# A transformer chain on one core: the sums of a double norm one tile later, and value projections in blocks of half the inputs by 512 columns

### What is the reference?

```python
x = rms_norm(h, final_norm)                 # end of the first block
h = rms_norm_2(x, g_mix)                    # norm of a norm: "mix2" in the kernel
qa, ka, va, qd, kd, vd = split(h @ w_in)    # vd: 512 columns
...
kv = rms_norm_2(mem, g_mem) @ w_ckv         # 2048 columns, the last 1024 are the values
...
x = x + square(relu(rms_norm_2(x, g_mlp) @ w_up)) @ w_down
return rms_norm_2(x, g_final)
```

### Which lines change?

The norm: the second squares of the double norm go to a buffer of their own (`sq2`), and for the norm that follows an MLP VectorE adds the squares of tile t - 1 behind the residual of tile t instead of adding those of tile t behind its own split. This holds for the norms behind all three MLPs ("kv", "mix2", "final2"); only "mix2" is double. The value projections: the two blocks of `vd` and the four of the memory's values are cut as 512 inputs by 512 columns instead of 1024 inputs by 256 columns; sums stay in PSUM over two blocks, and VectorE takes them out behind the second block only, in two instructions for `vd` and two for each pair of the memory's blocks.

```diff
+        sq2 = place("sq2", [P, S], at=XOFF + 2 * KB)
...
-        def square_of(name, t):
-            return rstd[:, :] if name == "mix0" and t % 2 == 0 else sq
+        def square_of(name, t, p):
+            if name == "mix0":
+                return rstd[:, :] if t % 2 == 0 else sq
+            return sq2[:, :] if p else sq
+
+        def square_free(k, name, t, p):
+            if name == "mix0":
+                return k["a0"] + t - 2
+            return k["a0"] + len(k["squares"]) * (t - 2) + p + 1 if t > 1 else 0
...
-                    wait(act, acc_ready, k["a0"] + m * (t - 1 - two) + p)
+                    wait(act, acc_ready, square_free(k, name, t, p))
...
+        def tensor_wide(pe, blk, half, a_hi, a_lo, tiles, first_bank, inner=None):
+            par = blk % 2
+            wide = lambda side, k: side[:, par, :, :].rearrange("p a b -> p (a b)")[:, S * k:S * k + S]
+            pe.wait_ge(split_ready, blk + 1)
+            for t in range(tiles):
+                if inner is not None and t == tiles // 2:
+                    inner()
+                if half == 0:
+                    pe.wait_ge(tile_free, 2 * blk + t + 1)
+                for k in range(4):
+                    mm = three(pe, ps[:, first_bank + t, :], a_hi[:, 4 * half + k, P * t:P * t + P], a_lo[:, 4 * half + k, P * t:P * t + P],
+                               wide(w_hi, k), wide(w_lo, k), half == 0 and k == 0, half == 1 and k == 3)
+                if half == 1 and (t + 1) % (tiles // 2) == 0:
+                    mm.then_inc(tile_done, 1)
+            if half == 0:
+                mm.then_inc(tile_done, 2)
...
+                if late > 0:
+                    vector_tile(dve, following, late - 1, splits=False)
                 if seven(slot + 1):
                     sums_and_lows(slot + 1)
...
                 if late >= 0:
-                    vector_tile(dve, following, late)
+                    vector_tile(dve, following, late, squares=False)
                     for t in range(late + 1, late + 4):
                         late_output(t)
-                        vector_tile(dve, following, t)
+                        vector_tile(dve, following, t - 1, splits=False)
+                        vector_tile(dve, following, t, squares=False)
+                if late == 4:
+                    vector_tile(dve, following, KT - 1, splits=False)
...
-            tensor_block_N(pe, b["in"] + 7, (b["in"] + 7) % 2, WHOLE)
+            tensor_wide(pe, b["in"] + 7, 0, h_hi, h_lo, QT, 0)
...
-            tensor_block_N(pe, b["in"] + 8, (b["in"] + 8) % 2, WHOLE, inner=second_scores)
+            tensor_wide(pe, b["in"] + 8, 1, h_hi, h_lo, QT, 0, inner=second_scores)
...
-            tensor_linear_N(pe, b["ckv"] + 4, 4, MEMORY)
+            for q in range(4):
+                tensor_wide(pe, b["ckv"] + 4 + q, q % 2, m_hi, m_lo, 2, 2 * (q // 2))
...
-            vector_linear(dve, b["in"] + 7, 1, to_N(dve, vd))
+            next_split(dve, "vector", b["in"] + 7, 0, 0)
+            dve.engine_nop().then_inc(tile_free, 2)
...
-            dve.wait_ge(tile_done, 2 * blk + 1)
-            to_N(dve, vd)(0, 1, 0, 2 * (blk % 2)).then_inc(tile_free, 1)
+            def wide_values(j):
+                dve.wait_ge(tile_done, 2 * blk + j + 1)
+                dve.tensor_tensor(vd[:, 2 * j:2 * j + 2, :], ps[:, 2 * j:2 * j + 2, :],
+                                  rcol[:, 2 * j:2 * j + 2].unsqueeze(2).broadcast_to([P, 2, S]), ALU.mult).then_inc(tile_free, 1)
+            wide_values(0)
             second()
-            dve.wait_ge(tile_done, 2 * blk + 2)
-            to_N(dve, vd)(0, 1, 1, 2 * (blk % 2) + 1).then_inc(tile_free, 1)
+            wide_values(1)
...
-            vector_linear(dve, b["ckv"] + 4, 4, memory_v)
+            for q in range(4):
+                blk = b["ckv"] + 4 + q
+                vector_split(dve, blk + 1, (blk + 1) % 2)
+                if q % 2 == 0:
+                    dve.engine_nop().then_inc(tile_free, 2)
+                for j in (0, 1) if q % 2 else ():
+                    dve.wait_ge(tile_done, 2 * blk + j + 1)
+                    dve.tensor_scalar(c_v[:, j, S * (q // 2):S * (q // 2) + S], ps[:, 2 * (q // 2) + j, :], rcol[:, j:j + 1], None,
+                                      ALU.mult).then_inc(tile_free, 1)
```

More of the change, by code:

```diff
@@ L297, in scalar_tile @@
             for p, (src, n, g, into) in enumerate(k["squares"] if squares else []):
-                two = name == "mix0"
                 if t > 0:
-                    wait(act, acc_ready, k["a0"] + m * (t - 1 - two) + p)
-                act.activation((into if t == 0 else square_of(name, t))[:, 0:n], src[:, t, :], ACT.Square,
+                    wait(act, acc_ready, square_free(k, name, t, p))
+                act.activation((into if t == 0 else square_of(name, t, p))[:, 0:n], src[:, t, :], ACT.Square,
                                scale=1.0 if g is None else g[:, t:t + 1]).then_inc(sq_ready, 1)
@@ L316, in vector_tile @@
                     wait(dve, acc_ready, k["a0"] + m * (t - 1) + p)
-                    dve.tensor_tensor(into[:, 0:n], into[:, 0:n], square_of(name, t)[:, 0:n], ALU.add).then_inc(acc_ready, 1)
-            if k["parts"] == "double" and t == KT - 1:
+                    dve.tensor_tensor(into[:, 0:n], into[:, 0:n], square_of(name, t, p)[:, 0:n], ALU.add).then_inc(acc_ready, 1)
+            if squares and k["parts"] == "double" and t == KT - 1:
                 dve.wait_ge(acc_ready, k["a1"] - 1)
@@ L2420, in _ @@
                           between={1: lambda dve: vector_root(dve, "cross")})
-            def memory_v(i, u, j, bank):
-                return dve.tensor_scalar(c_v[:, j, span(BLK * (2 * i + u), BLK)], ps[:, bank, 0:BLK], rcol[:, j:j + 1], None, ALU.mult)
-            vector_linear(dve, b["ckv"] + 4, 4, memory_v)
+            for q in range(4):
[7 more added lines that the diff above has]
+                                      ALU.mult).then_inc(tile_free, 1)
             vector_linear(dve, b["cq"], 4, to_T(dve, c_q), between=vector_cross(dve))
@@ L2494, in constants, with wide_blocks @@
     return c
+def wide_blocks(w):
+    return [np.ascontiguousarray(w[S * half:S * half + S, S * c:S * c + S].reshape(4, P, S).transpose(1, 0, 2)).reshape(P, KT, BLK)
+            for c in range(w.shape[1] // S) for half in (0, 1)]
 def layout(i):
@@ L2507, in layout @@
     win = weight_blocks(i["w_in_2"][0])
-    blocks += [win[3], win[5], win[4], win[6], win[0], win[1], win[2], win[7], win[8]]
-    blocks += weight_blocks(i["w_out_2"][0]) + weight_blocks(i["w_ckv_2"][0]) + weight_blocks(i["w_cq_2"][0])
+    blocks += [win[3], win[5], win[4], win[6], win[0], win[1], win[2]] + wide_blocks(i["w_in_2"][0][:, 7 * BLK:])
+    blocks += weight_blocks(i["w_out_2"][0]) + weight_blocks(i["w_ckv_2"][0][:, :D]) + wide_blocks(i["w_ckv_2"][0][:, D:]) + weight_blocks(i["w_cq_2"][0])
     blocks += weight_blocks(i["w_co_2"][0]) + mlp_blocks(i["w_up_2"][0], i["w_down_2"][0])
```

### What did one profiled run look like?

The page is one execution under the profiler, slowest core; times in us unless marked ns, Lnnn a source line. Parts: engine busy times, 40 slices in busy tenths (PEclk is TensorE's granted clock), DMA queues, the critical chain, the costliest instruction groups (busy, mean ns, idle before and its releaser), DMA issues.

```text
span 2046.0 us, 28876 instructions
## 1 busy us (share of the span) xinstructions
PE 1973.9 (96%) x11806; PEld 1677.5 (82%) x11806; DVE 1374.7 (67%) x1856; ACT 855.3 (42%) x1252; POOL 243.1 (12%) x315
## 2 busy tenths in 40 slices
PE   7999999999999889999999999898799999999998
PEld 6876789999988766778899998687689778989896
DVE  5347586777764777756777776678775347677774
ACT  4226453333432316654433343475652235333432
POOL 1010000000003205530000000064600200000001
PEclk9999999999999989999999999899999999999998
DMA  5220123233234430002223323131034113223231
GB/s 196 103 83 1 62 86 105 99 104 103 91 108 131 146 101 2 2 22 103 86 101 103 103 87 120 67 103 52 24 122 150 57 62 103 104 83 118 89 103 62
DMA packets 30012, 181.37 MB, mean 89 GB/s; under 512 B 4736, under 2 KB 5888, under 8 KB 9408
## 3 DMA queue, kind: packets, MB, share of 16 engines
q1 hardware_dynamic: 27072, 172.22, 24.8%
q0 software_dynamic: 1952, 6.03, 1.0%
q10 hardware_dynamic: 864, 1.36, 0.2%
HBM read 172.78 MB, written 2.10 MB: 85 GB/s over the span
## 4 chain that ended last, share of the span: by engine, by line
PE 88%; DVE 6%; ACT 3%; issue 2%; POOL 1%; DMA 0%; POOLq 0%; ACTq 0%; DVEq 0%
PE ps L519 25%; PE ps L520 25%; PE ps L521 25%; PE ps L1700 2%; PE ps L1736 2%; PE ps L1717 2%; PE ps L1053 1%; PE ps L1039 1%; DVE w_lo L505 1%; ACT leftT L1104 1%; DVE f_probs L1534 1%; PE ps L1202 1%; PE ps L1180 1%; ACT w_hi L500 1%; DVE x_res L466 0%
## 5 line engine op out<-in xcount | busy, mean ns | idle before, releaser
L519 PE MATMUL ps<-o_hi,w_hi 128*128 128x512 f32 x1024 | 401.4, 392 | 6.8 <-DVE o_lo L1284 2.5
L520 PE MATMUL ps<-o_lo,w_hi 128*128 128x512 f32 x1024 | 399.5, 390 | 0.0
L521 PE MATMUL ps<-o_hi,w_lo 128*128 128x512 f32 x1024 | 398.9, 390 | 0.0
L500 ACT ACTIVATE w_hi<-w_raw 128x2048 fp32r<-128x2048 f32 x120 | 229.6, 1913 | 371.1 <-PE ps L521 365.1
L519 PE MATMUL ps<-h_hi,w_hi 128*128 128x512 f32 (+1 forms) x960 | 346.5, 361 | 19.5 <-DVE h_lo L310 15.9
L521 PE MATMUL ps<-h_hi,w_lo 128*128 128x512 f32 (+1 forms) x960 | 342.8, 357 | 0.0
L520 PE MATMUL ps<-h_lo,w_hi 128*128 128x512 f32 (+1 forms) x960 | 342.7, 357 | 0.0
L505 DVE TENSOR_TENSOR w_lo<-w_raw,w_hi 128x2048 fp32r<-128x2048 f32 x120 | 278.4, 2320 | 69.7 <-ACT w_hi L500 69.5
L519 PEld LDWEIGHTS ps<-o_hi,w_hi 128*128 128x128 f32 x1024 | 192.8, 188 | 47.7 <-DVE o_lo L1284 3.3
L521 PEld LDWEIGHTS ps<-o_hi,w_lo 128*128 128x128 f32 x1024 | 192.6, 188 | 40.5
L520 PEld LDWEIGHTS ps<-o_lo,w_hi 128*128 128x128 f32 x1024 | 192.9, 188 | 38.3 <-issue 0.2
(11 more groups left out here) (350 smaller groups left out, 3521.3 us busy)
## 6 DMA issues: line engine op xcount, KB each, us to landing
w_raw<-in_wstream SPq DMA_DIRECT2D x159, 1024.0 KB, 4.8
x_res<-in_xT SPq DMA_DIRECT2D x4, 512.0 KB, 4.7
e_cmp<-kv_nat POOLq DMA_DIRECT2D x8, 128.0 KB, 6.6
k_slc<-kv_nat POOLq DMA_DIRECT2D x8, 128.0 KB, 2.7
k_win<-kv_nat POOLq DMA_DIRECT2D x8, 128.0 KB, 7.0
mem_in<-in_memT POOLq DMA_DIRECT2D x1, 1024.0 KB, 5.1
out_T<-x_res SPq DMA_DIRECT2D x4, 256.0 KB, 2.2
out_T<-x_res ACTq DMA_DIRECT2D x4, 256.0 KB, 2.8
```

What stands on the lines that cost most here:

```text
L500: act.activation(w_hi[:, par, :, :], w_raw[:, par, :, :], ACT.Copy).then_inc(hi_ready, 1)
L519: pe.matmul(o, l_hi, r_hi, start=first, stop=False)
L520: pe.matmul(o, l_hi, r_lo, start=False, stop=False)
L521: return pe.matmul(o, l_lo, r_hi, start=False, stop=last)
```

### How fast was the old version?

| | |
|---|---|
| median of 3 runs | 2044.99 us |
| profiled execution, its own time | 2047.82 us |
| its span | 2046.0 us |
| TensorE (PE) busy | 1973.9 us, 96% |
| VectorE (DVE) busy | 1374.7 us, 67% |
| ScalarE (ACT) busy | 855.3 us, 42% |
| TensorE on the chain that ended last | 88% |
| VectorE on it | 6% |
| mean granted clock of TensorE | 0.986 of full |

### What was predicted before the run?

TensorE was taken to bound the kernel nearly everywhere, but not at the double norm, where it waits for `h_lo`. Terms: -4.2 - 0.8 - 1.3 + 0.7 - 0.4 = about -6 us, giving 2039.2 us, range 2036.6 to 2041.8.

### Faster or slower?

About level: a run takes 0.44% less time than it did.

The changed kernel takes 2036.64 us (median of 5 runs, 2035.85 to 2036.77) against 2044.99 us (2044.14 to 2047.91), a ratio of 0.9956 with a 95% interval of 0.9942 to 0.9969: 9.0 us faster by the ratio, 8.4 us by the medians. Faster by over 0.2%, as forecast, but by more than the 5.8 us predicted.

The account below looks back on a forecast made before the run.

Parts of the forecast that it names:

- The norm brings the last `h_lo` 4.2 us forward: Double norm: 2.8 us a tile instead of 4.22, over three tiles behind tile 4, brings the last `h_lo` 4.2 us forward.
- The tiles are late because one square buffer goes to and fro: Double norm: `h_lo` of the last tiles come 4.22 us apart because VectorE and ScalarE hand one square buffer to and fro.
- TensorE waits for just the last tile: Double norm: TensorE waits only for the last `h_lo`, so bringing it forward saves 4.2 us.
- If the shorter waits keep the clock up, another 1 to 2 us, counted at a third: Behind the double norm: shorter waits may keep TensorE's clock up, 1 to 2 us, counted at a third, 0.4 in the sum.
- 0.8 us at `vd`: Around `vd`: two evacuations of 1.27 us together leave VectorE's chain, the wider last one returns 0.6, about 0.8 us remain.
- 1.3 us at the memory's values: Memory's values: 512-column matmuls save some 0.015 us on each of 96 pairs, 1.3 us.
- outrun the weight stream: Memory's values: four blocks each stall 2 us and a lower clock eats the norm's gain, 2051 us; slower by over 0.2%: 0.03.
- 0.7 us lost at the end: Very end: the last add of squares stands behind the last residual, so the final root starts some 0.7 us later.

### Why was the prediction too small?

The main cause of the outcome is the double norm. Its two changes, the second square buffer and the sums one tile behind, alone took the kernel from 2045.25 to 2036.52 us. In the trace the `h_lo` of a tile (the low part, which TensorE needs for its next step) comes every 2.66 us instead of every 4.22, TensorE no longer waits for the last tiles, and the stretch from the root of the norm ahead of the MLP (`mlp1`) to that of the double norm behind it (`mix2`) is 10.2 us shorter. The step of the prediction that failed is the size of this term: it put 4.2 us on the waits and 0.4 us on the clock, and the traces show 8.3 and 1.9.

- "The norm brings the last `h_lo` 4.2 us forward": the mechanism was right, and this term was mis-sized. It came 9.0 us forward (1301.14 to 1292.12). The prediction took 2.8 us for a tile (2.66 measured, so 1.56 us saved and not 1.4) but counted the gain on three tiles only, behind tile 4, and left tile 4 where it was. From tile 1 on the same two engines handed the tiles to and fro in the same way, one block earlier, so VectorE came to tile 4 4.3 us sooner (1288.48 to 1284.14). Not all of the 9.0 us are of use: TensorE begins its block at 1289.03 and would want tile 7 after seven steps of 0.68 us, at 1293.8; before, it had it at 1301.95. That is 8.1 us of waiting. In the kernel before with unused matmuls put into these waits, at full clock, the stretch was 8.3 us longer than after the change.
- "The tiles are late because one square buffer goes to and fro": that is half of it. Each turn had two waits of 0.79 us, one for the squares in the shared buffer and one for `h_hi`, which only the order of VectorE's work made. With the second buffer alone a tile took 3.54 us, and the kernel was 4.3 us faster; with the later sums alone it took 3.35 us, and the time did not change (2045.92 us). The change has both, so the sum does not suffer from this.
- "TensorE waits for just the last tile": it waited for three, 6.7 us in all by the list of waits. That list counts from the modelled end of a matmul, which overlaps the next; the delay against the steady pace is 8.1 us. A wait read as idle time is too small by the overlap, each time it occurs.
- "If the shorter waits keep the clock up, another 1 to 2 us, counted at a third": the waits went altogether and some 10 us at half clock with them. With matmuls filling the waits of the old norm the clock stayed at 2.4 GHz, and the stretch was 1.9 us shorter than in the trace before and 2.8 us shorter than in a second trace with the old norm. So the size was about right, and the chance was too low for the traced execution; 1.9 stood against the 0.4 in the sum. The Trainium skill (TensorE: Matmul & The Clock Gate, HAM oscillation) puts the price of such a spell at its length times one half, by an estimate 5 us here. The runs show less, as for much of the spell TensorE stood still: only nine matmuls behind the last wait ran at 0.425 us instead of 0.227, which is 1.8 us.
- "0.8 us at `vd`": 0.9 us in the traces of before and after. The two evacuations that left VectorE's path gave 1.2 us from the root of the double norm up to TensorE's first attention scores, in every trace with the wide blocks; that some of it comes back through the wider one behind them (1.24 us in place of 0.70) is argued, since traces with the same blocks differ by up to 1.4 us there.
- "1.3 us at the memory's values": 1.2 us. The blocks did not outrun the weight stream; between 1520 and 1580 us TensorE waits for `w_lo` once, for 0.8 us, where it waited twice, for 2.0 us in all, before. With both value projections changed alone the kernel took 2044.17 us, 1.8 us faster, within 3.7 faster to 0.2 slower.
- "0.7 us lost at the end": 1.0 us. With the last norm put back into its old order the kernel took 2034.50 us, and the last residual stood 2.86 us in front of the root and not 4.32, of which 0.55 us is a faster clock.

By traces the terms are -8.3 - 1.9 - 0.9 - 1.2 + 1.0 + 0.2 = -11.1 us, by medians -8.4. The profiled execution of the kernel before was 2.8 us over its median, which covers the difference. The mean granted clock of each execution says something of where that lies. Of the 40 executions of the kernel before that were timed beside the experiments, nine had 0.986, as the traced one, and took 2047.2 to 2049.7 us; the others had 0.987 to 0.989 and took 2043.8 to 2047.2 us. A difference of 0.003 over 2046 us is, by an estimate, 12 us at half clock, about as long as the spell at the double norm. The kernels in which TensorE does not stand still there (the whole change, the norm part alone, the waits filled, the last norm in its old order) never had less than 0.988 in 25 executions. So an execution at the median of the kernel before may lack that spell, or another as long: the 1.9 us of the clock are shown for the traced execution alone, and which spell the others lack no trace shows.

It also stays open what the value projections add on top of the norm: 2.1 us in the traces, nothing between 2036.52 us (norm alone) and 2036.64 us (all), whose intervals are 3 us to either side. Alone they do give about that much: sorted afterwards by clock, their five executions at 0.986 have a median of 2045.2 us against 2047.8 for the kernel before on the same chip, and their four at 0.988 and 0.989 one of 2042.4 against 2045.1.

### What carries over to other kernels?

Where two engines hand a tile to and fro, count every wait of one turn, and every turn since the hand-over began, not only those at which the consumer is seen to wait: the lateness there has been built up over all of them. Of the two waits in a turn, one taken away (by a second buffer, or by another order) gave 4.8 or 4.0 us in the trace, both 10.2. And an order that puts work off in the middle of a program can stand in the way at its end, where nothing follows to hide it: here the add that now follows the last residual cost about 1 us, so the last user of the same helper wants its own order.

### What did the runs show of the hardware?

- With waits of TensorE of 0.9, 3.3 and 2.6 us, three matmuls between one and the next, the granted clock fell to 1.2 GHz within the second and stayed there for some 10 us, until 4 us behind the start of the first matmul after the third. With two waits (0.7 and 2.6 us, or 1.7 and 2.4) it fell after the second and stayed for 3.5 us. With 31 unused matmuls in the waits it did not fall.
- That spell of 10 us cost 1.9 to 2.8 us, as TensorE waited through much of it.
- Back to back at 2.4 GHz, float32 (rounded) matmuls each with their own weight load start every 0.227 us at 512 columns and every 0.120 us at 256: 0.213 and 0.107 us of columns and 0.013 us on top of each. This is all that wider matmuls can win here, 0.013 us a pair. The Trainium skill (TensorE: Matmul & The Clock Gate, Part 1) puts the extra on back-to-back matmuls at about 0.0025 us at 2.4 GHz; here, where each has its own weight load, the measured one is five times that.
